# The low parts of the projections' weights: VectorE and GpSimd side by side, or VectorE alone

## The chip, the cores and the metric

The kernel runs on 8 cores of one Trainium2 chip. Each core computes the output of 128 of the 1024 latent tokens; nothing is exchanged between the cores. The metric is the device time in microseconds of the slowest core.

## The reference

One layer of a diffusion backbone, in float32, with two sub-layers. The first normalises the tokens, projects them with one wide weight, and runs two token mixers: a retention in both directions and a convolution branch. Each branch has its own output projection; the two are gated, added and projected once more. The second sub-layer (PEER) takes 16 of 16384 experts per head for 8 heads, each expert one row of `expert_u` and one of `expert_v`.

```python
def _mixer(h, w_in, log_gamma, w_ret_o, conv_w, conv_b, conv_norm_g, conv_norm_b, w_conv_o, w_out, rope, state_f, state_b):
    proj = h @ w_in
    q, k, v, g_ret, glu_a, glu_b, gate_a, gate_b = jnp.split(proj, IN_SPLITS, axis=-1)
    ...
    branch_a = (y * jax.nn.silu(g_ret)) @ w_ret_o
    ...
    branch_b = u @ w_conv_o
    merged = jax.nn.sigmoid(gate_a) * branch_a + jax.nn.sigmoid(gate_b) * branch_b
    return merged @ w_out
```

## The kernel before, in words

Four stages follow each other, each a function with a block of five engine programs: `normalise`, `attend` (keys, scores, convolution), `mix` (the rest of the first sub-layer, about 270 to 480 us in the profile) and `peer` (the experts, 480 us to the end).

**Products in two parts.** TensorE takes the operands of the products concerned here as a high and a low part. ScalarE copies a float32 tile to the rounded type (the high part, `st_hi`, line 188), and a subtraction raw minus high gives the low part (`st_lo`, line 200). Each product is then three matmuls (lines 252 to 254): high by high, high by low, low by high.

**The stream.** `Stream` moves all weights and tokens through SBUF in units of 128x2048 floats (1 MB). SP loads them in the order of a plan (`plan_units`), into 3 raw buffers, later 7, of which two lie in the tile `weights`. A unit's high and low parts are made in two halves of 128x1024, in a ring of four halves (`HALVES`), so those of two units fit. Before ScalarE writes a high half, TensorE has to have used the half four before it. A raw buffer is loaded again once the unit in it has been split.

**Kinds of units.** "pe" units aren't split. "both" units (the keys' weights, 4) and "split" units (pairs of token tiles, `x`, 10) are split by halves: GpSimd makes the low part of the first half, VectorE that of the second, 1024 columns each. "shared" units (20: `ga` and `gb` for the gates, `conv`, `ret` and `out` for the three output projections, four of each) are the change's concern: GpSimd makes the first 384 columns (`POOL_SHARE`) of each half and VectorE the other 640. Two semaphores count the finished pieces, one an engine; TensorE and SP wait for both.

**The order of the work in `mix`.** It is written out by hand (`MIX_ORDER`): g0-g2, x0-x3, g3, x4, ga0, ga1, x5-x7, v0, x8, v1, ga2, x9, ga3, gb0-gb3, v2, v3, conv0-conv3, ret0-ret3, out0, out2, out1, out3. All engines go through the same list, each in its own order of instructions. ScalarE and both subtracting engines work two units ahead: in the step of unit n they split unit n + 2. On VectorE the rest of a step follows behind that: the modulation of the token sums (`modulate`, lines 1219 to 1223; the last two steps of it behind the splits of gb0 and gb1), the variance of the convolution branch (`on_vector`, lines 279 to 287, in the step of ga2), the gating of y (line 1244, in the step of v3, behind the split of conv1) and the two merges (lines 1310 to 1320, in the steps of ret1 and ret3, behind the splits of ret3 and out2). A merged half is transposed by TensorE (line 1359, after ret2 and out0) and split again for the `out` units (lines 1077 and 1235, the latter reading PSUM). The last `out` units are followed by two norms; TensorE transposes h2, and `peer` begins.

**`peer`.** TensorE makes 8 queries (line 1689), with ScalarE copying each (line 1535). VectorE picks the experts of a head; GpSimd issues the gathers of the experts' rows (line 1570), 128 of 1 MB, with a ring of ten. ScalarE's first gelu (line 1551) stands behind its part in all eight queries; the ring moves on only from there.

Of the kernel before, what the change touches and what calls it, by code (L numbers as in the profile page):

```python
# [39 lines left out]
UNIT = 2048  # L40
# [44 lines left out]
def f32(ap):  # L85
    return ap.bitcast(F32)


class Stream:
# [6 lines left out]


    RAWS, MORE, HALVES = 3, 2, 4
    POOL_SHARE = 384

    def __init__(self, nc, p, parts, plan):
        self.nc = nc
# [36 lines left out]

    def lows(self, n, half):  # L140

        both = self.before(n, ("split", "both")) + 2 * self.before(n, ("shared",))
        if self.kinds[n] == "shared":
            return [both + half + 1] * 2
        return [both + 1, both + half]

    def wait_split(self, eng, n):
        self.wait_parts(eng, n, 1)
# [41 lines left out]
    def split_low(self, engine, eng, n, which):  # L190

        if not self.is_split(n):
            return
        shares = [(which, slice(0, UNIT // 2))]
        if self.kinds[n] == "shared":
            shares = [(half, (slice(0, self.POOL_SHARE), slice(self.POOL_SHARE, UNIT // 2))[which]) for half in range(2)]
        for half, at in shares:
            raw, hi, lo = self.places(n, half)
            eng.wait_ge(self.high, 2 * self.nth(n) + half + 1)
            engine.tensor_tensor(lo[:, at], raw[:, at], f32(hi[:, at]), ALU.subtract).then_inc(self.low[which], 1)  # L200

    def wait_parts(self, pe, n, half):
        for low, count in zip(self.low, self.lows(n, half)):
# [1639 lines left out]
```

## Time and profile before

| | us |
|---|---|
| median of 3 runs | 929.36 (929.29 to 929.62) |
| span of the profiled execution, its slowest core | 925.1 |
| TensorE matmuls busy | 735.2 (79%) |
| VectorE busy | 633.3 (68%) |
| GpSimd busy | 320.5 (35%) |
| ScalarE busy | 230.0 (25%) |
| line 200 on GpSimd | 84.7 in the raw buffers' 44 pieces |
| line 200 on VectorE | 60.1 in the raw buffers' 44 pieces |

Busy shares are averages over four stages with different limits. From about 560 us on the DMA engines are busy 98 to 99% of the time; in `mix` they aren't, and there the engines set the pace. What decides for the change is which wait ends last in `mix`, so the rows below are from single places of the trace.

### The profile page before, as it was taken

The numbers are of one execution on the slowest core, as the hardware profiler recorded it, in microseconds if no ns is written. First come the engines' busy times: TensorE is split into PE (matmuls) and PEld (weight loads), VectorE is DVE, ScalarE is ACT, GpSimd is POOL, SyncE is SP. The second block draws the span as 40 slices with busy tenths as digits, with TensorE's granted clock in tenths as the row PEclk, the third lists the DMA queues.
The fourth block names the chain that finished last, engine by engine and source line by source line (L and its number), as shares of the span: only waits on it lengthen the run. The fifth ranks groups of instructions, "written<-read, shape, count | busy, mean of one in ns | idle before, by whom it ended". The sixth has DMA issues, their size and how long they took to land. (4 is left out here: it accounts for less than half of the span.)

```text
span 925.1 us, 8281 instructions; the slowest of 8 cores (910.7 to 925.1 us)
## 1 busy us (share of the span) xinstructions
PE 735.2 (79%) x2700; PEld 462.3 (50%) x2700; DVE 633.3 (68%) x1401; ACT 230.0 (25%) x424; POOL 320.5 (35%) x246
## 2 busy tenths in 40 slices
PE   5768999999989789979887797949686665748664
PEld 0168888888866568757657743313232222213221
DVE  0084879898967986877858088576676858585544
ACT  0266312121213342566531111010101111010001
POOL 0023151634324761435524043525233332425310
PEclk9979999999998778878999777877879797979998
DMA  6965856565659764968936979999999999999993
GB/s 199 316 214 183 265 172 213 171 222 164 227 141 292 251 201 125 327 228 270 322 116 186 335 219 337 335 335 329 340 339 335 329 342 338 325 341 340 337 334 124
DMA packets 38343, 243.26 MB, mean 263 GB/s; under 512 B 6542, under 2 KB 6926, under 8 KB 10648
## 3 DMA queue, kind: packets, MB, share of 16 engines
q0 software_dynamic: 18432, 134.23, 43.2%
q1 hardware_dynamic: 18700, 103.24, 34.7%
q10 hardware_dynamic: 1168, 5.26, 1.7%
q8 instruction: 22, 0.36, 0.2%
q14 instruction: 21, 0.17, 0.1%
HBM read 242.14 MB, written 0.57 MB: 262 GB/s over the span
## 5 line engine op out<-in xcount | busy, mean ns | idle before, releaser
L1704 PE MATMUL pr_acc<-pr_row,pr_diagonal 128*128 128x512 f32 x512 | 272.0, 681 | 113.8 <-DVE pr_diagonal L1651 113.6
L1704 PEld LDWEIGHTS pr_acc<-pr_row,pr_diagonal 128*128 128x128 f32 x512 | 104.0, 214 | 281.3 <-DVE pr_diagonal L1651 171.7
L1570 POOL DMA_INDIRECT pr_row<-in_experts,pr_expert x128 | 140.6, 1098 | 275.7 <-PE pr_acc L1704 242.4
L1642 DVE SCALAR_TENSOR_TENSOR pr_row<-pr_row,h 128x1024 f32<-128x1024 f32 x128 | 156.6, 1224 | 85.3 <-DMA pr_row<-in_experts,pr_expert 85.0
L200 POOL TENSOR_TENSOR st_lo<-st_raw,st_hi 128x384 fp32r<-128x384 f32 (+1 forms) x44 | 84.7, 1932 | 89.0 <-ACT st_hi L188 88.7
L1551 ACT ACTIVATE pr_acts<-pr_dots 128x1 f32<-128x1 f32 x128 | 26.0, 203 | 313.9 <-DVE pr_row L1642 313.9
L1651 DVE TENSOR_SCALAR pr_diagonal<-ident,pr_acts,pr_gates 128x128 f32<-128x128 f32 x128 | 54.7, 428 | 59.7 <-ACT pr_acts L1551 59.3
L188 ACT ACTIVATE st_hi<-st_raw 128x1024 fp32r<-128x1024 f32 x58 | 59.5, 1053 | 83.2 <-DMA st_raw<-in_w_k 26.3
L200 DVE TENSOR_TENSOR st_lo<-st_raw,st_hi 128x640 fp32r<-128x640 f32 (+1 forms) x44 | 60.1, 1391 | 24.1 <-ACT st_hi L188 23.8
L586 DVE SCALAR_TENSOR_TENSOR conv<-padded,taps,conv 128x128 f32<-128x128 f32 x240 | 72.1, 377 | 0.2
L811 DVE SCALAR_TENSOR_TENSOR at_total<-st_raw,c_silu,at_total 128x512 f32<-128x512 f32 x56 | 57.6, 1028 | 2.0
L252 PE MATMUL at_k_bank<-h_hi,st_hi 128*128 128x512 f32 x128 | 51.6, 403 | 0.0
L254 PE MATMUL at_k_bank<-h_hi,st_lo 128*128 128x512 f32 x128 | 50.7, 396 | 0.0
L253 PE MATMUL at_k_bank<-h_lo,st_hi 128*128 128x512 f32 x128 | 50.7, 396 | 0.0
L252 PE MATMUL mx_z_bank<-st_hi,mx_w_hi 128*128 128x512 f32 x80 | 36.6, 458 | 10.6 <-issue 6.6
L463 PE MATMUL n_row_bank<-st_raw,c_silu 128*2 128x512 f32 x64 | 30.6, 631 | 15.1 <-DMA st_raw<-in_w_mod 15.1
L912 PEld LDWEIGHTS at_k_bank<-own,st_raw 128*128 128x128 f32 x256 | 35.0, 190 | 6.3 <-issue 5.5
L912 PE MATMUL at_k_bank<-own,st_raw 128*128 128x160 f32 x256 | 36.8, 302 | 1.2 <-PE at_k_bank L254 1.2
L253 PE MATMUL mx_z_bank<-st_lo,mx_w_hi 128*128 128x512 f32 x80 | 35.5, 444 | 0.0
L254 PE MATMUL mx_z_bank<-st_hi,mx_w_lo 128*128 128x512 f32 x80 | 35.4, 443 | 0.0
L545 POOL TENSOR_TENSOR h_lo<-n_x,h_hi 128x512 fp32r<-128x512 f32 x8 | 11.2, 1399 | 68.4 <-ACT h_hi L409 68.4
L525 DVE TENSOR_TENSOR weights<-n_row_bank,weights 2x512 f32<-2x512 f32 x4 | 2.7, 679 | 43.6 <-PE n_row_bank L463 43.6
(270 smaller groups left out, 1115.9 us busy)
## 6 DMA issues: line engine op xcount, KB each, us to landing
st_raw<-in_w_mod_late SPq DMA_DIRECT2D x16, 1024.0 KB, 7.7
st_raw<-in_token_pairs SPq DMA_DIRECT2D x10, 1024.0 KB, 12.6
st_raw<-in_w_mod SPq DMA_DIRECT2D x8, 1024.0 KB, 9.5
st_raw<-in_w_glu SPq DMA_DIRECT2D x8, 1024.0 KB, 6.0
n_x<-in_tokens SPq DMA_DIRECT2D x10, 512.0 KB, 12.2
st_raw<-in_w_query SPq DMA_DIRECT2D x5, 1024.0 KB, 6.5
st_raw<-in_w_q SPq DMA_DIRECT2D x4, 1024.0 KB, 18.1
st_raw<-in_w_k SPq DMA_DIRECT2D x4, 1024.0 KB, 7.2
```

What stands on the lines that cost most here:

```text
L188: self.nc.scalar.activation(hi, raw, ACT.Copy).then_inc(self.high, 1)
L200: engine.tensor_tensor(lo[:, at], raw[:, at], f32(hi[:, at]), ALU.subtract).then_inc(self.low[which], 1)
L252: nc.tensor.matmul(out, s_hi, m_hi, start=start, stop=False)
L253: nc.tensor.matmul(out, s_hi, m_lo, start=False, stop=False)
L254: return nc.tensor.matmul(out, s_lo, m_hi, start=False, stop=stop)
L586: add = v.scalar_tensor_tensor(out=cv[:, j, :], in0=taken, scalar=taps[:, j, w:w + 1], in1=cv[:, j, :], op0=ALU.mult, op1=ALU.add)
L811: add = v.scalar_tensor_tensor(out=total[:], in0=w[:, j, :], scalar=c, in1=total[:], op0=ALU.mult, op1=ALU.add)
L912: mm = nc.tensor.matmul(pair[part][:, 0:WIN], w[:, k, part * P:(part + 1) * P], own[:, k, :], start=(k == 0), stop=(k == KT - 1))
L1570: nc.gpsimd.indirect_dma_start(rows[slot % RING], None, a["experts"], bass.IndirectOffsetOnAxis(ap=expert[:, slot:slot + 1], axis=0)).then ...
L1642: v.scalar_tensor_tensor(out=u, in0=u, scalar=1.0, in1=h2[:], op0=ALU.mult, op1=ALU.mult, accum_out=dots[:, slot:slot + 1]).then_inc(dotte ...
L1651: v.tensor_scalar(diagonal[slot % DIAGONALS][:], ident, acts[:, slot:slot + 1], gates[:, slot:slot + 1], ALU.mult, ALU.mult).then_inc(weig ...
L1704: nc.tensor.matmul(acc[half][:], diagonal[slot % DIAGONALS][:], rows[slot % RING][:, D + half * HALF:D + (half + 1) * HALF], start=(slot = ...
```

## The change

The constant for GpSimd's share goes. Shared units are now split by VectorE alone, in two pieces of 1024 columns each, and GpSimd passes them over. "both" and "split" units stay as they were. The counts that TensorE and SP wait for follow: a shared unit adds two to VectorE's count and nothing to GpSimd's.

```diff
-    POOL_SHARE = 384
...
     def lows(self, n, half):
 
-        both = self.before(n, ("split", "both")) + 2 * self.before(n, ("shared",))
+        pool, dve = self.before(n, ("split", "both")), self.before(n, ("split", "both")) + 2 * self.before(n, ("shared",))
         if self.kinds[n] == "shared":
-            return [both + half + 1] * 2
-        return [both + 1, both + half]
+            return [pool, dve + half + 1]
+        return [pool + 1, dve + half]
...
         if not self.is_split(n):
             return
-        shares = [(which, slice(0, UNIT // 2))]
+        halves = (which,)
         if self.kinds[n] == "shared":
-            shares = [(half, (slice(0, self.POOL_SHARE), slice(self.POOL_SHARE, UNIT // 2))[which]) for half in range(2)]
-        for half, at in shares:
+            halves = (0, 1) if which else ()
+        for half in halves:
             raw, hi, lo = self.places(n, half)
             eng.wait_ge(self.high, 2 * self.nth(n) + half + 1)
-            engine.tensor_tensor(lo[:, at], raw[:, at], f32(hi[:, at]), ALU.subtract).then_inc(self.low[which], 1)
+            engine.tensor_tensor(lo, raw, f32(hi), ALU.subtract).then_inc(self.low[which], 1)
```

## Rows read from the trace of the kernel before

**Rows 1.** Cores: span and mean granted TensorE clock of four of the eight.
```profile
core 0: 925.1 us, clock 0.884
core 1: 924.6 us, clock 0.884
...
core 5: 910.7 us, clock 0.925
...
core 7: 924.0 us, clock 0.924
```

**Rows 2.** Chain that ended last, core 0: start us, us, what.
```profile
501.75 8.84 another core or an unknown queue
```

**Rows 3.** Timeline of ScalarE, first gelu, core 0, then core 5: start us, us, instruction.
```profile
532.40 0.20 ACT L1551 ACTIVATE pr_acts<-pr_dots 128x1 f32<-128x1 f32 x1
...
518.91 0.20 ACT L1551 ACTIVATE pr_acts<-pr_dots 128x1 f32<-128x1 f32 x1
```

**Rows 4.** Timeline of TensorE, core 0: in brackets the idle time before and its releaser.
```profile
401.06 0.77 PE L252 MATMUL mx_small<-st_hi,mx_own_hi 128*128 128x512 f32 x1 [4.07 <-DVE st_lo L200]
...
433.42 0.52 PE L252 MATMUL mx_small<-st_hi,mx_w_hi 128*128 128x512 f32 x1 [1.84 <-DVE st_lo L200]
...
451.75 0.69 PE L1359 MATMUL mx_t_bank<-ident,mx_z 128*128 128x128 f32 x4 [2.09 <-DVE mx_z L1320]
...
460.19 0.66 PE L1359 MATMUL mx_t_bank<-ident,mx_z 128*128 128x128 f32 x4 [0.63 <-DVE mx_z L1320]
...
464.26 0.47 PE L252 MATMUL mx_small<-st_hi,mx_w_hi 128*128 128x512 f32 x1 [0.61 <-POOL st_lo L200]
...
465.50 0.39 PE L254 MATMUL mx_small<-st_hi,mx_w_lo 128*128 128x512 f32 x1
```

**Rows 5.** Timeline of TensorE, core 7, first matmul of conv2.
```profile
439.32 0.77 PE L252 MATMUL mx_small<-st_hi,mx_w_hi 128*128 128x512 f32 x1 [3.93 <-DVE st_lo L200]
```

**Rows 6.** Timeline of VectorE, core 0: a piece of ga1, a half of a token unit.
```profile
331.58 0.82 DVE L200 TENSOR_TENSOR st_lo<-st_raw,st_hi 128x640 fp32r<-128x640 f32 x1 [2.27 <-ACT st_hi L188]
...
351.55 1.22 DVE L200 TENSOR_TENSOR st_lo<-st_raw,st_hi 128x1024 fp32r<-128x1024 f32 x1
```

**Rows 7.** Groups by line and form, VectorE, 300 to 485 us: busy us, mean ns.
```profile
L200 DVE TENSOR_TENSOR st_lo<-st_raw,st_hi 128x640 fp32r<-128x640 f32 x30 | 37.0, 1266 | 14.6 <-ACT st_hi L188 14.3
...
L1198 DVE SCALAR_TENSOR_TENSOR mx_s_parts<-weights,std,mx_s_parts 128x256 f32<-128x256 f32 x8 | 3.9, 485 | 0.3
```

**Rows 8.** Timeline of all engines at 399.3 us, core 0.
```profile
397.47 1.91 DVE L1223 SCALAR_TENSOR_TENSOR mx_z<-mx_row,mx_s_sums,mx_z 128x1024 f32<-128x1024 f32 x1
398.26 1.97 POOL L200 TENSOR_TENSOR st_lo<-st_raw,st_hi 128x384 fp32r<-128x384 f32 x1
399.30 1.61 DVE L200 TENSOR_TENSOR st_lo<-st_raw,st_hi 128x640 fp32r<-128x640 f32 x1
```

**Rows 9.** Timeline of GpSimd, core 0, the last two pieces of the stage.
```profile
465.68 3.15 POOL L200 TENSOR_TENSOR st_lo<-weights,st_hi 128x384 fp32r<-128x384 f32 x2
```

**Rows 10.** Timeline of VectorE, core 0, 383 to 463 us.
```profile
383.60 3.07 DVE L200 TENSOR_TENSOR st_lo<-st_raw,st_hi 128x640 fp32r<-128x640 f32 x2
...
388.82 0.98 DVE L286 SCALAR_TENSOR_TENSOR mx_root_c_y<-mx_root_c_y,mx_root_c_mean 128x128 f32<-128x128 f32 x1
389.84 0.29 DVE L287 SCALAR_TENSOR_TENSOR mx_root_c_rstd<-mx_root_c_y,mx_root_c_rstd 128x128 f32<-128x128 f32 x1
...
424.17 3.18 DVE L200 TENSOR_TENSOR st_lo<-st_raw,st_hi 128x640 fp32r<-128x640 f32 x2
...
428.61 3.93 DVE L1244 SCALAR_TENSOR_TENSOR mx_y<-mx_y,mx_root_y_rstd,mx_silu_g 128x256 f32<-128x256 f32 x4
...
450.21 0.68 DVE L1318 TENSOR_TENSOR h<-mx_small,mx_gate_a 128x512 f32<-128x512 f32 x1
...
462.46 0.83 DVE L200 TENSOR_TENSOR st_lo<-st_raw,st_hi 128x640 fp32r<-128x640 f32 x1 [0.25 <-ACT st_hi L188]
```

**Rows 11.** Timeline of ScalarE, core 0, last high part of ret3.
```profile
446.90 1.06 ACT L188 ACTIVATE st_hi<-st_raw 128x1024 fp32r<-128x1024 f32 x1 [0.28 <-PE mx_small L254]
```

## The prediction, made before the changed kernel was built or run

> **What bounds the kernel now.** I read the cores first. The profiled execution ends on core 0 at 925.1 us, core 1 and core 7 are within 1.1 us of it, core 5 is done at 910.7 [rows 1]. The measured time, 929.36 us, is 4.26 us above the profiled span; I carry that difference over unchanged. So the time falls only if cores 0, 1 and 7 all gain.
>
> Next the chain of work that ended last. It begins at 481 us, behind the stage that this change touches, and runs through the expert queries, a stall of 8.84 us before ScalarE's copy of the fifth query [rows 2], and then the gathers of the experts, which fill the DMA queues to the end. The first gelu (line 1551) starts at 532.40 on core 0 and at 518.91 on core 5, and their spans end 392.7 and 391.8 us later [rows 1, 3]. The last 392 us are a fixed block behind the first gelu: whatever the mixer stage gains or loses before 481 us moves the end by as much, as long as the stall keeps its length. The stall lies behind the first gathers, which move with the mixer too.
>
> Last the mixer stage itself (about 270 to 480 us). There TensorE has the work of three matmuls a product and waits little, but where it waits it waits for low parts or for what VectorE does behind them: 4.07 us at 401, 1.84 us at 433 (3.93 us at the same place on core 7), 2.09 us at 452, 0.63 us at 460, 0.61 us at 464 [rows 4, 5]. These waits are the path that sets the time of the stage. GpSimd is a third busy over the span and would seem a free helper for VectorE.
>
> **What the change removes.** Forty subtractions of 384 columns leave GpSimd (20 shared units, two halves each; units of w_gate_a, w_gate_b, w_conv_o, w_ret_o, w_out). The k units and the token units keep their half on GpSimd, and nothing changes before about 320 us nor in the expert stage's code.
>
> **What it adds.** VectorE's 40 pieces grow from 640 to 1024 columns. A full half on VectorE alone takes 1.22 us, seen in the token units; a 640 piece that starts first takes 0.82 us [rows 6]. So the naive price is 0.40 us a piece, 16 us of VectorE's time. But the 640 pieces don't take 0.82: the 30 in the raw buffers average 1.27 us [rows 7]. The reason shows where both engines are at work. GpSimd's piece at 398.26 takes 1.97 us, and VectorE's 640 piece that starts at 399.30 inside it takes 1.61 us, 0.8 longer than alone [rows 6, 8]. At the tail of the stage GpSimd's last two pieces, of 384 columns only, take 3.15 us [rows 9], so a half is ready every 1.6 us, although GpSimd does nothing else. The two don't work side by side, they take turns; one half costs the pair about 0.8 + 0.75 us against 1.22 for VectorE alone. VectorE's busy sum therefore stays about where it is: 40 times 1.22 is 49 us, against 51 for 40 pieces at the 1.27 mean.
>
> The Trainium skill (SBUF — State Buffer, "Who interferes with whom") says that VectorE and GpSimd share one port pair, an exclusive lock held for a whole instruction, and that a VectorE operation with two SBUF inputs needs it. By that rule the pieces are serial; the trace agrees with 1.61 and 1.97 us above. Against the change stands a remark in the Trainium skill (Perfetto Trace Analysis, "Optimizing Scalar/DVE Operations") that breaking up instructions may let work finish sooner where there are bubbles elsewhere. Without the lock it would hold here, and the change would cost the naive price, which is my slower rival.
>
> Other VectorE work with two SBUF inputs is held up as well: a 128x128 operation (line 286) took 0.98 us where its like beside it (line 287) took 0.29 [rows 10], a 128x1024 one (line 1223) 1.91 us [rows 8] against some 1.3 by its size (the 1024 columns of rows 6 take 1.22), and the four of line 1244, 128x256, took 3.93 us in all [rows 10], where operations of that form run at 0.485 us in this stage [rows 7]. This waiting goes, since GpSimd has nothing to do there.
>
> **The sum, along core 0's waits** (minus is earlier).
> - Unit ga1, near 332: VectorE was first there, 0.82 [rows 6] becomes 1.22, and the modulation behind it feeds TensorE's wait. +0.40.
> - Units ga3, gb0, gb1, 383 to 401: VectorE is busy without a break and TensorE waits for gb1. Two pieces in 3.07 become 2.45 (-0.62) [rows 10]; line 286 -0.69; line 1223 -0.60; the first piece of gb1 1.61 to 1.22 (-0.39). The pair of gb0 I leave as it is: one piece alone and one held up are 0.82 + 1.61 = 2.43, two full ones 2.44. Sum -2.30, less than the wait of 4.07, so all of it counts. The next unit finds VectorE as far ahead of before as TensorE is; its wait stays.
> - Unit conv2, 433: the pair of conv1 3.18 to 2.44 (-0.74), line 1244 3.93 to 1.94 (-1.99) [rows 10], first piece of conv2 +0.40: -2.33. TensorE waited 1.84 on core 0, so -1.84 there; core 7 with its 3.93 gets all of -2.33.
> - Unit ret3 and the merge behind it: VectorE does four pieces before the merge (line 1318) at 450.21 [rows 10]. The last high part ends at 446.90 + 1.06 = 447.96 [rows 11]; plus 1.22 that is 449.18. -1.03 of a wait of 2.09. Matmuls behind a long wait run slower for a while: the first takes 0.77 us behind 4.07 us of idling, 0.52 behind 1.84 [rows 4]. A wait cut to 1.06 may spare some four to six of these 0.25 us here, 0 to 1.3 us that I don't count, since core 1 lies only 0.5 behind and needn't have them.
> - Unit out2 and the second merge: the piece was alone, +0.40.
> - Tail, out1 and out3: four full pieces from 462.46 [rows 10] end at about 467.3, where GpSimd's last ended at 465.68 + 3.15 = 468.83 [rows 9]. The start is where VectorE starts on them now: its high part ends then, and the turned low parts before it stand on PSUM. TensorE then sets the pace: from the first to the sixth matmul of a half 1.24 us [rows 4], some 1.45 a half, so the last half starts at about 462.46 + 1.22 + 4.35 = 468.03 instead of some 468.88, right behind GpSimd's last piece. -0.85.
> Total 0.40 - 2.30 - 1.84 - 1.03 + 0.40 - 0.85 = -5.2 us. Core 1 becomes 924.6 - 5.2 = 919.4, core 0 919.9 or less with the sparing, core 7 924.0 - 5.7 = 918.3. I take 919.4 + 4.26 = 923.7 us.
>
> Hidden at no cost: GpSimd's idle time; the later low parts of units that lie two ahead in the ring of four halves; SP's loads, which wait for both low parts of a buffer's former unit. If one of those covers is thin, a piece costs up to 0.40 and is in the range. The waits on GpSimd's semaphore stay in the code, but count only older token units; no new wait is made.
>
> **Rivals.**
> - Slower: no turns are taken, the long pieces have another cause, and each piece on the path grows by 0.40. Six pieces in ga3 to gb1, three before conv2, one or two before each merge: 11 or 12 pieces, +4.6 us, 934 us. It decides if VectorE's pieces on the path measure over 1.4 us. The pairs in [rows 8, 9] against the piece alone in [rows 6] speak against it. 0.08.
> - A wash: the mixer gains, but the stall before the fifth query grows by as much. The row of 8.84 us names no releaser on the core [rows 2], so what sets its length isn't seen; core 5, 14 us ahead at the end and 13.5 at the first gelu [rows 1, 3], shows what such a delay is worth. A loss of 4 to 6 us there gives 928 to 930, 929 us. 0.13.
> - Half: ScalarE's high parts come next. They wait until TensorE has used the half four before; where TensorE's wait shrinks, ScalarE ends last. Only the tail, the merge and half of the rest stay: -2.6 us, 926.5 us. 0.20.
> - More: the stall shortens or the clock stays up. Core 7, later than core 0 in the mixer (its wait at 439 is core 0's at 433 [rows 4, 5]) and yet done 1.1 us before it, then sets the end: 918.3 + 4.26 = 922.5, with the clock's 1.3 us 921. It is the low end. 0.05.
> - The change doing nothing can be left out: the pieces are generated by this function alone.
>
> **How the numbers follow.** The forecast of 923.7 (922 to 926) has 0.54. A measurement tells 0.2%, 1.9 us, from no change. Faster by over that: forecast, half and more, 0.54 + 0.20 + 0.05 = 0.79. Within it: 0.13. Slower: 0.08. For 8 in 10 the range takes the forecast, the half case and the low end, and part of the wash: 919.5 to 929.
>
> **What would show it.** VectorE's 40 pieces of 1024 columns at a mean of 1.2 to 1.3 us; line 1244 near 0.45 us each and line 1223 of gb0's time near 1.3; TensorE's wait for gb1 near 2 us and for conv2 near 0 on core 0 and 1.6 on core 7; the transpose of h2 about 5 us earlier on every core; first gelu to end still 392 us. Wrong would be a first gelu that hasn't moved although the transpose of h2 has (the wash), pieces at 1.6 us (the slower rival), or TensorE's waits of the same length with high parts as their releaser (the half).

## The result, and the profile after

| | before | after |
|---|---|---|
| median, four runs each on one chip | 929.41 us (929.29 to 929.62) | 920.1 us (918.21 to 922.35) |
| ratio | | 0.989 (95% interval 0.9864 to 0.9915) |
| span of the profiled execution | 925.1 | 916.6 |
| VectorE busy / GpSimd busy | 633.3 / 320.5 | 622.3 / 268.3 |
| first matmul of ga0 to the transpose of h2, median of eight cores | 149.2 | 137.8 |

The change gains 9.3 us, against 5.7 predicted: the sign and the place are right, the size is not. 919.2 us, which is 0.989 of 929.41, lies 0.3 us below the range; the median of the four runs, 920.1, is 3.6 us below the forecast. Executions in which a die's granted clock fell are left out of the ratios and times here; where a chip showed them often, the interval is wide.

The cores of the profiled execution after [rows 1]:
```profile
core 0: 906.3 us, clock 0.934
core 1: 913.0 us, clock 0.938
core 2: 911.6 us, clock 0.928
core 3: 916.6 us, clock 0.933
core 4: 911.4 us, clock 0.916
core 5: 905.5 us, clock 0.911
```
Part 1 of the profile's page, after, has VectorE busy for less time than before although each of its 40 pieces grew from 640 to 1024 columns:
```profile
PE 702.5 (77%) x2700; PEld 442.2 (48%) x2700; DVE 622.3 (68%) x1401; ACT 230.0 (25%) x424; POOL 268.3 (29%) x206
```
The groups by line and form on VectorE, core 0, 300 to 485 us (busy us, mean ns), say why [rows 7]. Those of the second row are shared pieces only, at 1.22 us; the first row still holds token halves that meet GpSimd's. Over all eight cores each of the 320 shared pieces takes 1.21 to 1.23 us:
```profile
L199 DVE TENSOR_TENSOR st_lo<-st_raw,st_hi 128x1024 fp32r<-128x1024 f32 x37 | 45.7, 1264 | 13.8 <-ACT st_hi L187 13.3
...
L199 DVE TENSOR_TENSOR st_lo<-weights,st_hi 128x1024 fp32r<-128x1024 f32 x10 | 11.8, 1220 | 4.7 <-ACT st_hi L187 4.7
```
VectorE's timeline on core 0 after, at the places of [rows 6, 8, 10] (lines are one lower than before):
```profile
377.52 2.36 DVE L199 TENSOR_TENSOR st_lo<-st_raw,st_hi 128x1024 fp32r<-128x1024 f32 x2
...
382.04 0.29 DVE L285 SCALAR_TENSOR_TENSOR mx_root_c_y<-mx_root_c_y,mx_root_c_mean 128x128 f32<-128x128 f32 x1
382.36 0.29 DVE L286 SCALAR_TENSOR_TENSOR mx_root_c_rstd<-mx_root_c_y,mx_root_c_rstd 128x128 f32<-128x128 f32 x1
382.69 1.70 DVE L1266 TENSOR_TENSOR conv<-conv,mx_root_c_rstd 128x128 f32<-128x128 f32 x8
...
389.16 1.28 DVE L1222 SCALAR_TENSOR_TENSOR mx_z<-mx_row,mx_s_sums,mx_z 128x1024 f32<-128x1024 f32 x1
390.36 2.35 DVE L199 TENSOR_TENSOR st_lo<-st_raw,st_hi 128x1024 fp32r<-128x1024 f32 x2
...
417.04 1.67 DVE L1243 SCALAR_TENSOR_TENSOR mx_y<-mx_y,mx_root_y_rstd,mx_silu_g 128x256 f32<-128x256 f32 x4
418.63 4.63 DVE L199 TENSOR_TENSOR st_lo<-st_raw,st_hi 128x1024 fp32r<-128x1024 f32 x4
```
Two full pieces take 2.36 us where two shorter ones took 3.07; the 128x128 operation went from 0.98 to 0.29, the 128x1024 one (1223 before, 1222 after) from 1.91 to 1.28, the four of the gating of y from 3.93 to 1.67. One operation of the same kind was in the trace of before, and not in the prediction's sum: the eight of line 1267 (1266 after), which went from 2.53 to 1.70:
```profile
390.17 2.53 DVE L1267 TENSOR_TENSOR conv<-conv,mx_root_c_rstd 128x128 f32<-128x128 f32 x8
```
From the two pieces of ga3 to the first piece of gb1 VectorE takes 390.36 - 377.52 = 12.84 us instead of 399.30 - 383.60 = 15.70 [rows 8, 10].

TensorE's waits after, core 0, then that of conv2 on core 3 [rows 4, 5]:
```profile
391.73 0.76 PE L251 MATMUL mx_small<-st_hi,mx_own_hi 128*128 128x512 f32 x1 [3.01 <-DVE st_lo L199]
397.78 0.47 PE L251 MATMUL mx_small<-st_hi,mx_own_hi 128*128 128x512 f32 x1 [1.74 <-DVE st_lo L199]
...
420.00 0.47 PE L251 MATMUL mx_small<-st_hi,mx_w_hi 128*128 128x512 f32 x1 [0.83 <-DVE st_lo L199]
...
437.01 0.66 PE L1358 MATMUL mx_t_bank<-ident,mx_z 128*128 128x128 f32 x4 [0.94 <-DVE mx_z L1319]
444.20 0.66 PE L1358 MATMUL mx_t_bank<-ident,mx_z 128*128 128x128 f32 x4 [0.94 <-DVE mx_z L1319]
447.84 0.47 PE L251 MATMUL mx_small<-st_hi,mx_w_hi 128*128 128x512 f32 x1 [0.18 <-DVE st_lo L199]
...
424.32 0.47 PE L251 MATMUL mx_small<-st_hi,mx_w_hi 128*128 128x512 f32 x1 [0.81 <-DVE st_lo L199]
```
Cut into stretches by the first matmul of each unit in TensorE's timeline, with the median of eight cores for each (medians don't add up to the last line), the mixer reads as follows (the prediction's terms were read from core 0):

| from, to | before | after | difference | predicted |
|---|---|---|---|---|
| ga0, x5 | 9.95 | 11.7 | +1.75 | +0.40 |
| x5, ga2 | 39.0 | 37.4 | -1.6 | 0 |
| ga2, gb1 | 22.25 | 17.6 | -4.65 | -2.30 |
| gb1, conv0 | 24.25 | 22.9 | -1.35 | 0 |
| conv0, conv2 | 9.75 | 6.7 | -3.05 | -1.84 |
| conv2, ret0 | 9.0 | 7.4 | -1.6 | 0 |
| ret0, out0 | 13.8 | 12.9 | -0.9 | -1.03 |
| out0, transpose of h2 | 22.2 | 21.1 | -1.1 | -0.45 |
| ga0, transpose of h2 | 149.2 | 137.8 | -11.4 | -5.2 |

### The profile page after: what moved, and what is told of

It reads as the page before. It is cut to its first block, busy times and chain, and to the rows that moved or that the text cites. A ratio compares the mean times of both kernels' runs of the same rounds, so it can differ in the third digit from the quotient of the medians.

```text
span 916.6 us, 8241 instructions; the slowest of 8 cores (905.1 to 916.6 us)
## 1 busy us (share of the span) xinstructions
PE 702.5 (77%) x2700; PEld 442.2 (48%) x2700; DVE 622.3 (68%) x1401; ACT 230.0 (25%) x424; POOL 268.3 (29%) x206
## 4 chain that ended last, share of the span: by engine, by line
DMA 23%; PE 12%; DVE 7%; issue 4%; another core or an unknown queue 2%; POOL 1%; ACT 1%; DVEq 0%; POOLq 0%
DMA pr_row<-in_experts,pr_expert 23%; PE pr_acc L1703 8%; PE pr_q_bank L1688 3%; POOL pr_row L1569 1%; DVE pr_diagonal L1650 1%; PE pr_s_bank L1694 1%; DVE pr_hit L1621 1%; DVE pr_hit L1625 1%; DVE pr_found L1627 0%; DVE pr_rest L1592 0%; DVE pr_top_i L1600 0%; ACT pr_acts L1550 0%; DVE pr_top_i L1601 0%; DVE pr_cand_rest L1610 0%
## 5 line engine op out<-in xcount | busy, mean ns | idle before, releaser
L1703 PE MATMUL pr_acc<-pr_row,pr_diagonal 128*128 128x512 f32 x512 | 256.7, 644 | 133.2 <-DVE pr_diagonal L1650 133.2
L1569 POOL DMA_INDIRECT pr_row<-in_experts,pr_expert x128 | 145.0, 1133 | 359.9 <-PE pr_acc L1703 237.4
L1703 PEld LDWEIGHTS pr_acc<-pr_row,pr_diagonal 128*128 128x128 f32 x512 | 97.4, 202 | 291.9 <-DVE pr_diagonal L1650 196.5
L1641 DVE SCALAR_TENSOR_TENSOR pr_row<-pr_row,h 128x1024 f32<-128x1024 f32 x128 | 156.5, 1223 | 90.0 <-DMA pr_row<-in_experts,pr_expert 89.7
L1650 DVE TENSOR_SCALAR pr_diagonal<-ident,pr_acts,pr_gates 128x128 f32<-128x128 f32 x128 | 57.9, 452 | 58.2 <-ACT pr_acts L1550 58.2
L199 DVE TENSOR_TENSOR st_lo<-st_raw,st_hi 128x1024 fp32r<-128x1024 f32 x44 | 58.8, 1360 | 21.7 <-ACT st_hi L187 21.2
L585 DVE SCALAR_TENSOR_TENSOR conv<-padded,taps,conv 128x128 f32<-128x128 f32 x240 | 68.6, 363 | 0.2
L199 POOL TENSOR_TENSOR st_lo<-st_raw,st_hi 128x1024 fp32r<-128x1024 f32 x14 | 39.7, 2840 | 69.9 <-ACT st_hi L187 69.9
L810 DVE SCALAR_TENSOR_TENSOR at_total<-st_raw,c_silu,at_total 128x512 f32<-128x512 f32 x56 | 54.3, 970 | 2.0
L251 PE MATMUL mx_z_bank<-st_hi,mx_w_hi 128*128 128x512 f32 x80 | 34.3, 429 | 17.3 <-DVE mx_z L1218 7.5
L868 PE MATMUL at_k_bank<-h_ctx,st_raw 128*128 128x256 f32 x128 | 30.4, 398 | 2.3 <-PEq L60 2.3
```

The lines of the kernel that those rows point to most:

```text
L199: engine.tensor_tensor(lo, raw, f32(hi), ALU.subtract).then_inc(self.low[which], 1)
L251: nc.tensor.matmul(out, s_hi, m_hi, start=start, stop=False)
L585: add = v.scalar_tensor_tensor(out=cv[:, j, :], in0=taken, scalar=taps[:, j, w:w + 1], in1=cv[:, j, :], op0=ALU.mult, op1=ALU.add)
L810: add = v.scalar_tensor_tensor(out=total[:], in0=w[:, j, :], scalar=c, in1=total[:], op0=ALU.mult, op1=ALU.add)
L1569: nc.gpsimd.indirect_dma_start(rows[slot % RING], None, a["experts"], bass.IndirectOffsetOnAxis(ap=expert[:, slot:slot + 1], axis=0)).then ...
L1641: v.scalar_tensor_tensor(out=u, in0=u, scalar=1.0, in1=h2[:], op0=ALU.mult, op1=ALU.mult, accum_out=dots[:, slot:slot + 1]).then_inc(dotte ...
```

## The experiments

Below, "the stretch" is that of the last line of the table. Ratios are to the kernel before, run on the same chip beside each kernel; the kernel before stood at 923.4 us beside the needless subtractions and memsets on GpSimd and the runs with one stage at a time, at 930.6 beside the first repeats, the first run with tokens and the first with matmuls, and at 945.5 to 946.2 beside the rest.

**Does GpSimd harm VectorE, and by what?** In the changed kernel, a needless subtraction on GpSimd at each of the 40 shared halves (lines added; the operands' shapes are left out):
```diff
+                        pool.wait_ge(stream.high, 2 * stream.nth(m) + half + 1)
+                        chain.step(g.tensor_tensor(dummy[:], ones[...], ident[...], ALU.subtract))
```


> The changed kernel, with one needless GpSimd subtraction of 128x384 added at each of the 40 shared halves: it reads two small constant buffers of SBUF, writes a scratch buffer, and nothing waits for it; the output stays as it was. VectorE still makes every shared low part alone. Theory of the turns (what was lost before is VectorE held up by any GpSimd subtraction that runs beside it): VectorE's 1024 pieces rise well above 1.22 us on the mean, TensorE's waits for gb1 and conv2 come back, the stretch from unit ga0 to the transpose of h2 goes from 138 us back to 145 to 151, and the time to 926 to 933 us. Rival (the loss before was that TensorE had to wait for two engines with different backlogs, and GpSimd's own work harms nobody): pieces stay at 1.2 to 1.3, the stretch at 138, the time at 918 to 922 us.

Ratio 1.0124 (1.0102 to 1.0145); the stretch is 157.6 us. Then the same with `g.memset(dummy[:], 1.0)`:

> The same, but GpSimd's added operation is a memset of 128x384 of scratch, which writes SBUF and reads none. If GpSimd's turn is taken by any operation of it, the time is that of the run with the subtraction (926 to 933 us). If only its reading of SBUF stands in VectorE's way (the Trainium skill, SBUF - State Buffer, "Who interferes with whom", has a VectorE operation with two SBUF inputs contend with GpSimd operations that read SBUF), the memsets cost nothing and it stays at 918 to 922 us.

913.76 and 912.56 us, 0.989 of 923.4 (two executions, so without an interval); the stretch is 138.0. Groups by line on VectorE and GpSimd, core 3, with subtractions:
```profile
L199 DVE TENSOR_TENSOR st_lo<-weights,st_hi 128x1024 fp32r<-128x1024 f32 x10 | 15.0, 1525 | 7.1 <-ACT st_hi L187 7.0
...
L1224 DVE TENSOR_TENSOR mx_z<-mx_z_bank,mx_row 128x512 f32<-128x512 f32 x8 | 5.1, 680 | 0.0
...
L1172 POOL TENSOR_TENSOR mx_dummy<-ones,ident 128x384 f32<-128x384 f32 x40 | 65.8, 1644 | 62.6 <-ACT st_hi L187 61.2
```
and with memsets:
```profile
L199 DVE TENSOR_TENSOR st_lo<-weights,st_hi 128x1024 fp32r<-128x1024 f32 x10 | 11.8, 1217 | 4.7 <-ACT st_hi L187 4.7
...
L1224 DVE TENSOR_TENSOR mx_z<-mx_z_bank,mx_row 128x512 f32<-128x512 f32 x8 | 5.1, 682 | 0.8 <-issue 0.8
...
L1172 POOL MEMSET mx_dummy<- 128x384 f32 x40 | 16.7, 418 | 86.3 <-ACT st_hi L187 86.2
```
Nothing waits for either, so only the engines' meeting can cost time ("held", below, is an operation that lasts longer for it). The subtractions bring back the held pieces and the four gatings of y at 3.9 us:
```profile
434.71 3.91 DVE L1249 SCALAR_TENSOR_TENSOR mx_y<-mx_y,mx_root_y_rstd,mx_silu_g 128x256 f32<-128x256 f32 x4
434.97 4.50 POOL L1172 TENSOR_TENSOR mx_dummy<-ones,ident 128x384 f32<-128x384 f32 x4 [2.50 <-ACT st_hi L187]
```
The memsets leave the pieces as they were (1217 against 1216 to 1220 ns). Over all cores the mean of the 320 shared pieces is 1.67 us beside the subtractions and 1.22 beside the memsets, none of these over 1.23. And VectorE's operations with one input in PSUM (line 1224) stay at 0.68 us in both. By the Trainium skill (SBUF — State Buffer, "Who interferes with whom") a VectorE operation with two SBUF inputs contends only with a GpSimd operation that reads SBUF; these rows agree with both halves of it. The expected size was too small: 157.6 us is 8 us above the kernel before. VectorE makes the full pieces here as well, and that they account for the 8 us is an argument, not measured by itself.

With `g.tensor_copy` of 384 columns, one SBUF input:

> The changed kernel, with a needless copy of 128x384 on GpSimd at each of the 40 halves: one read of SBUF instead of two (the subtraction) or none (the memset). If it is the length of GpSimd's reading operation that VectorE waits for: VectorE's 1024 pieces in the raw buffers rise to 1.4 to 1.6 us (1.35 with memsets, 1.71 with subtractions), ratio to the kernel before 0.993 to 1.006, less harm than the subtraction's 1.0124. If a one-input operation of GpSimd does not take turns with VectorE: as with memsets, 1.35 us and a ratio near 0.989.

Ratio 0.9898 (0.9814 to 0.9982), the stretch 141.8, the shared pieces at 1.36 us on the mean of all cores. A one-input read holds VectorE too, for less; the time can't be told from that of the memsets. From the timeline of the tile, core 3, duration ns min/median/max; the spread is GpSimd's own share of the meeting:
```profile
L1172 POOL TENSOR_TENSOR mx_dummy<-ones,ident x40: 995/1869/2057, 321.8 to 479.4; 128x384 f32<-128x384 f32 x40
```
```profile
L1172 POOL COPY mx_dummy<-ident x40: 502/1380/2673, 339.4 to 482.3; 128x384 f32<-128x384 f32 x40
```

**The same needless work on VectorE**, behind its shared pieces:
```diff
+                        chain.step(v.tensor_tensor(dummy[:], ones[...], ident[...], ALU.subtract))
```


> The changed kernel, with the same needless subtraction of 128x384 as in the run on GpSimd, 40 times, but made by VectorE itself, behind each pair of shared halves; nothing waits for it and the output stays as it was. It takes some 0.5 us alone (a 128x512 of this kind takes 0.68), 20 us of VectorE's time in all. Theory (VectorE's order of work, not TensorE's waits, sets the pace of the gates and of conv; GpSimd's subtraction of 1.64 us each holds VectorE for longer than it would need to do the work itself): slower than the changed kernel, by 8 to 16 us, but faster than the run with the same subtractions on GpSimd (1.0124 of the kernel before): ratio to the kernel before 0.997 to 1.008. Rival (VectorE has slack beside TensorE): ratio 0.988 to 0.993.

Ratio 1.0097 (1.0063 to 1.0132), slower than expected; the stretch is 151.5 to 158.9 us on cores 4 to 7, at mean clocks of 0.89 to 0.90. So VectorE has little slack in the mixer, and 384 columns cost the kernel about the same on the idle engine (1.0124, 1.0102 to 1.0145) as on the busy one. That is the case for the change.

**One stage at a time.** The kernel before, with only the gates' eight units, then only the twelve of conv, ret and out, made by VectorE alone:
```diff
-            plan += [(..., "pe" if name in ("g", "v") else "shared")]
+            plan += [(..., "pe" if name in ("g", "v") else "alone" if name in ("ga", "gb") else "shared")]
```


> The kernel before, with the change made for the eight gate units (ga, gb) alone; the twelve units of conv, ret and out stay shared between VectorE and GpSimd. The traces of before and after differ by +1.75 us up to unit x5, by -5.5 from there to gb1, and by some -7 from gb1 to the transpose of h2. If the gain is local (each stage gains what its own pieces no longer wait), this takes the first two: -3.7 us in the mixer, some 925.5 to 926.5 us. If the gain comes all at once (the clock, or one wait that ends last), it is near 929 or near 920 us.

> The other part: the kernel before with the change made for the twelve units of conv, ret and out alone, gates shared. If the gain is local: ga0 to gb1 as before, then -7 us up to the transpose of h2, some 922.5 to 924 us; with the run on the gates it adds up to the whole gain of 9.3 us. If the gain is all at once, near 929 or near 920 us.

0.9943 (0.9921 to 0.9964) and 0.9943 (0.9925 to 0.9962): 5.3 us each, 10.6 together, against 10.2 for the memset run on that chip, which has the whole change. The gain in time is local and adds up (in the stretch it is 6.6 and 6.8 us, together more than the 11.4 of both). With the gates alone, ga0 to x5 is 11.7 us, x5 to ga2 36.9 and ga2 to gb1 17.6, as after; with the outputs alone it is 9.95, 39.7 and 21.45, as before, and then 6.7 from conv0 to conv2.

**Does the part behind the mixer move?**

> The kernel before, unchanged, profiled on the chip of these runs, so that its trace can be laid beside theirs. If the block behind the first gelu is the same whatever the mixer does, the time from the first gelu to the end is the same here as in the changed kernel on this chip, on the median of the cores. If the change lengthened it (as the profile of after, 394.3 against 393.1 us on the mean of eight cores, seems to show), it is some 1 to 2 us shorter here.

> The changed kernel, unchanged, on the same chip. Its four times fell in two groups (918.2 to 918.4, 921.8 to 922.4). Ratio to the kernel before 0.987 to 0.991. From unit ga0 to the transpose of h2 138 us against 149, on the median of the cores.

930.69 us (median of the kernel before there 930.6), and for the changed kernel 917.51 and 919.32 us, some 0.987 of it (two executions, without an interval). From the first gelu to the end is 394.6 us before and 395.1 after on the mean of eight cores, with single cores anywhere between 390.7 and 398.0; in the two profiles of the section above it was 393.1 and 394.5. A growth of 0.5 to 1.5 us isn't told apart from that scatter, and it is small beside the first gelu, which comes 9.9 us earlier on the mean (526.4 to 516.6).

**Are slow matmuls behind a wait part of it?** Behind a long wait 512 columns come every 0.43 us, TensorE's lower level of 1.2 GHz, elsewhere every 0.23. Core 2 before, first matmuls of conv2:
```profile
433.64 0.77 PE L252 MATMUL mx_small<-st_hi,mx_w_hi 128*128 128x512 f32 x1 [3.92 <-DVE st_lo L200]
434.21 0.63 PE L253 MATMUL mx_small<-st_lo,mx_w_hi 128*128 128x512 f32 x1
434.63 0.63 PE L254 MATMUL mx_small<-st_hi,mx_w_lo 128*128 128x512 f32 x1
435.06 0.63 PE L252 MATMUL mx_small<-st_hi,mx_w_hi 128*128 128x512 f32 x1
```
From ga0 to h2 the time without TensorE's gaps is 124.5 us before and 118.0 after (medians of eight cores), so more than half of the stretch's gain seemed to be clock. The kernel before, with needless matmuls in its waits:
```diff
+    KEEP_BUSY = {("x", 5): 12, ("gb", 1): 12, ("conv", 2): 6}
...
+                for _ in range(KEEP_BUSY.get((name, i), 0)):
+                    nc.tensor.matmul((z_bank if name == "conv" else t_bank)[0][:], own_hi[:, 0, :], own_hi[:, 0:4, :], start=True, stop=True)
```


> The kernel before, with needless matmuls of 512 columns on TensorE ahead of its three long waits: 12 ahead of unit x5, 12 ahead of gb1, 6 ahead of conv2. They read own_hi, write a bank that nobody reads then, and are to lie inside the waits of 4.2, 4.3 and 3.9 us (1.8 on two cores); the output stays as it was. VectorE and GpSimd do what they did, so the low parts come when they came. Theory (part of the gain was matmuls that run at the slower clock behind a long wait; matmul time without the gaps is 125.2 us from ga0 to h2 before and 118.8 after): the stretch loses 2 to 5 us, and the time falls by as much, to a ratio of 0.995 to 0.998. Rival (all of the gain is the waits themselves, and the clock follows something else): ratio 0.999 to 1.002.

Ratio 0.9992 (0.9968 to 1.0017). That is where the rival puts it; a gain of over 3 us is excluded, one of 2 isn't. TensorE's timeline, core 3 of this run:
```profile
395.89 2.90 PE L1417 MATMUL mx_t_bank<-mx_own_hi 128*128 128x512 f32 x12
400.37 0.47 PE L252 MATMUL mx_small<-st_hi,mx_own_hi 128*128 128x512 f32 x1 [1.58 <-DVE st_lo L200]
407.04 0.77 PE L252 MATMUL mx_small<-st_hi,mx_own_hi 128*128 128x512 f32 x1 [3.63 <-DVE st_lo L200]
```
The matmuls of gb1 now run at full speed, and the wait for gb2 is 3.63 us where it was 0.60 (core 0 of the kernel before on that chip). VectorE sets the pace; a slow matmul only fills a wait. Where VectorE is not behind, the clock does count: conv2 to ret0 falls from 9.1 to 6.6 or 8.1 us on cores 0 to 3. The stretch loses 1.4 us on the median of eight cores (149.6 to 148.2), which the time can't show; cores 4 to 7 of this run are at a granted clock of 0.81, which comes into that median. In the changed kernel:

> The changed kernel with needless matmuls of 512 columns inside TensorE's waits: 18 ahead of x5, 6 ahead of gb1, 4 ahead of gb2, 2 ahead of conv2. If VectorE sets the pace there, as the same in the kernel before suggests (0.9992; gb1's matmuls at full speed, and the wait for gb2 longer by as much): the same as the changed kernel within 0.2%. If slow matmuls behind the waits are on the path: 1 to 3 us less than the changed kernel.

Ratio 0.9916 (0.989 to 0.9943), against 0.9895 (0.986 to 0.9929) for the changed kernel beside it. No gain is seen.

**Number of pieces or their length?** `POOL_SHARE = 128` in the kernel before:

> The kernel before, with GpSimd's share of each shared half cut from 384 to 128 columns (VectorE 896 instead of 640). If the harm goes with the length of GpSimd's operations, a third of it is left: the stretch from ga0 to the transpose of h2 at 139 to 144 us, ratio to the kernel before 0.990 to 0.995. If each instruction of GpSimd costs the same whatever its size: little is gained, ratio 0.996 to 1.000. If sharing does help as long as the share is small: below the changed kernel, under 0.987.

> The kernel before with GpSimd's share cut to 128 columns, once more, since the run before it stood among executions with low clocks (0.9856, interval 0.9754 to 0.9957) though its stretch from ga0 to h2 was as short as the changed kernel's (137.5 us). If the harm goes with the time that GpSimd's operation holds VectorE, and 128 columns hold it no longer than the 128 columns save: the same as the changed kernel within 0.3%. If each of GpSimd's pieces still costs VectorE something that was hidden by the low clock: 0.992 to 0.996.

> The changed kernel beside the three below, for a ratio under the same conditions: 0.987 to 0.991, from ga0 to the transpose of h2 some 138 us.

0.9856 (0.9754 to 0.9957), then 0.9908 (0.9887 to 0.9928) against the changed kernel's 0.9895; the stretch is 137.5, then 139.3 where the changed kernel beside it has 141.5. GpSimd's 128 columns cost about what they save: a third of the share left is neither a third of the harm nor a gain. The mean of VectorE's 896-column pieces in the raw buffers is 1.19 us on core 3, close to the 1.22 of a full one.

**The rest of GpSimd's work.** The token units on VectorE too, then all low parts of the mixer (of the first, one of the changed lines; the counts follow):
```diff
-        if self.kinds[n] == "shared":
+        if self.kinds[n] in ("shared", "split"):
```


> The changed kernel, with the low parts of the ten token units made by VectorE alone too; GpSimd keeps the low parts of the mixing weights, of own and of the k units. In the profile of after the wait for unit x5 grew from 4.2 to 5.9 us, and the two VectorE operations ahead of it (lines 1221 and 1222) took 3.3 us each beside GpSimd's two token halves of 5.7 us together. Theory (turns): without these halves lines 1221 and 1222 fall to 1.3 to 1.8 us, the wait for x5 falls to 3 us or less, and the token stage gains 2 to 4 us more: ratio to the kernel before 0.982 to 0.987. Rival (in this stage VectorE's sum of work is the limit, and ten more halves of 1.22 us on it cost 12 us of its time): the stretch from x5 to gb1 grows by 3 us or more, ratio 0.989 to 0.995.

> The changed kernel with the token units' low parts on VectorE as well, once more with more rounds: its mixer, from the first matmul of g0 to the transpose of h2, was 189 us against 194 to 195, but its time only 2.5 us below the changed kernel's. If the end follows the mixer: 0.982 to 0.985. If what the mixer gains is given back behind it: 0.986 to 0.989.

> The changed kernel, with every low part of the mixer made by VectorE: the token units, the mixing weights (128x2048 and 128x512, twice) and own (128x1024). GpSimd does nothing in the mixer. In the run with the token units alone lines 1197 and 1222 still stood beside GpSimd's long pieces (8.8 us for seven of 0.49, 4.23 for one of 1.28). Theory (turns everywhere): these fall to 3.6 and 1.3, the token stage starts some 2 us earlier, ratio to the kernel before 0.980 to 0.986. Rival (VectorE is now the bound of the token stage as well; seven microseconds of long pieces on it, ahead of the parts that TensorE waits for, cost more than the turns): ratio 0.987 to 0.993.

Tokens: 0.987 (0.9827 to 0.9913), then 0.989 (0.9851 to 0.9928). Core 3 of the first, VectorE ahead of x5, then x5's first matmul:
```profile
334.22 1.23 DVE L1221 TENSOR_TENSOR mx_z<-mx_z,h 128x1024 f32<-128x1024 f32 x1
335.48 1.28 DVE L1222 SCALAR_TENSOR_TENSOR mx_z<-mx_row,mx_s_sums,mx_z 128x1024 f32<-128x1024 f32 x1
336.68 3.49 DVE L199 TENSOR_TENSOR st_lo<-st_raw,st_hi 128x1024 fp32r<-128x1024 f32 x3
...
338.04 0.77 PE L251 MATMUL mx_z_bank<-st_hi,mx_w_hi 128*128 128x512 f32 x1 [5.59 <-DVE st_lo L199]
```
The held operations are free, as the theory said, but x5 waits nearly as long (5.59 against 5.92 us on core 3): its low parts, which GpSimd made beside the modulation, now stand behind it in VectorE's order. From the first matmul of g0 to h2 the run has 189 us against 194.4, but its time, 916.7 against 918.4 us (medians of three executions and of two), is not told apart from the changed kernel's; in the second pair the stretch is 197.4 against 197.6 and the ratio 0.989 against 0.9895. With everything on VectorE (928.8 and 930.95 us, 0.983 of 946.2, without an interval) lines 1197 and 1222 fall as expected (here 1185 and 1210, 485 and 1284 ns), but ga0 to x5 is 13.6 us. That ratio lies in the range of its theory, but the changed kernel was not run on that chip beside it, so this version stays open. No version is shown to beat the changed kernel.

## Why the prediction was wrong in size

**The mechanism is shown.** The engines take turns where both read SBUF; VectorE's pieces measure 1.22 us, as predicted, and the naive price of 0.40 a piece isn't paid where GpSimd stood beside it. The slower rival wanted pieces over 1.4, and there is none. The wash fell: the first gelu moved with the mixer. The 4.26 us that were carried from span to time became 3.5. The half rival fell: no wait for a high part took the place of one for a low part in the gates or outputs.

**The step that failed first is the choice of core 0 as the path.** Its waits, and those of core 1, are no sample of the other six. Windows of 345 to 375 us (us, PE busy, granted clock, DMA share, GB/s), core 0 before, then core 2 before:
```profile
345.00:375.00 30.00, 30.00 (x128) 0.81 0.49 148
```
```profile
345.00:375.00 30.00, 29.18 (x140) 1.00 0.47 138
```
Cores 0 and 1 ran at 0.81 from the gates' first units to v3 (0.80 to 0.81 in 330 to 340 and in 412 to 425 us too), except behind waits; their matmuls come 0.26 us apart, those of the others 0.23. That is a property of the execution: after, it is cores 4 and 5 (0.81 in the same window), in the further profiles 4 and 5 before and 6 and 7 after. On such a pair of cores VectorE's delay is partly covered by slower matmuls: conv2's wait is 1.84 us there and 3.92 to 3.94 on the six others. The prediction had core 7's 3.93 and put it down to core 7 alone; cores 2 and 3, which ended at 923.7 and 922.6 us, were not looked at. The stretch from conv0 to conv2 fell by 3.1 on the six, and by 1.9, as predicted, only at 0.81.

Laid beside each other at like clocks, ga0 to the transpose of h2 (us; the mean of the two cores, the median of the six) shows the step plainly:

| cores | before | after | difference |
|---|---|---|---|
| at 0.81: 0 and 1 before, 4 and 5 after | 147.34 | 141.18 | -6.16 |
| the other six | 149.42 | 137.22 | -12.20 |
| repeat, at 0.81: 4 and 5 before, 6 and 7 after | 148.01 | 141.95 | -6.06 |
| repeat, the other six | 149.62 | 136.38 | -13.24 |

So the sum of -5.2 us was within 1 us for cores at 0.81, and less than half of what the others gain. Even its signs are there on core 4 after: no wait for conv2, and a wait for gb1 of 1.59 us, where 4.07 - 2.30 = 1.77 was forecast:
```profile
398.15 0.52 PE L251 MATMUL mx_small<-st_hi,mx_own_hi 128*128 128x512 f32 x1 [1.59 <-DVE st_lo L199]
```
The time gained less than 12 us because the slowest core sets it. Of the four runs of the changed kernel, the two at 918.2 and 918.4 us have no two neighbours among cores 0 to 3 with a mean clock under 0.92, and the two at 921.8 and 922.4 have such a pair there, at 0.906. From h2 to the first gelu cores 0 to 3 take 52 to 56 us before and after, cores 4 to 7 only 43 to 45, so a late pair there would end last. That this makes the two groups fits these four but isn't shown: in the repeat one run at 917.5 us has such a pair on cores 0 and 1.

**The sum ga3 to gb1 was undersized.** -2.30 became -4.65 from ga2 to gb1, and -3.1 at 0.81. VectorE's part of it is -2.86 on core 0: the two pieces of ga3 -0.71, line 286 -0.69, line 1223 -0.63, as in the working, and line 1267 -0.83, which was left out although its row stood between two that were used. The 0.39 for the first piece of gb1 fell away; both pieces of gb1 together took 2.35 before and after. On other cores line 279 was held as well:
```profile
381.51 2.46 DVE L200 TENSOR_TENSOR st_lo<-st_raw,st_hi 128x640 fp32r<-128x640 f32 x2 [0.59 <-ACT st_hi L188]
...
384.21 0.72 DVE L279 TENSOR_SCALAR mx_root_c_mean<-mx_chan_mean 128x128 f32<-128x128 f32 x1
...
397.91 2.35 DVE L200 TENSOR_TENSOR st_lo<-st_raw,st_hi 128x640 fp32r<-128x640 f32 x2
```
(core 2 before; line 279 is at 0.23 after). VectorE took 397.91 - 381.51 = 16.40 us there, 3.56 more than after. The remaining microsecond of the stretch lies ahead of these pieces, where ga2 to ga3 fell from 10.0 to 9.0 on the median (8.5 on four cores); at 0.81 it stayed at 9.55.

**Stretches taken at nothing moved, on the six.** x5 to ga2 gained 1.6 and gb1 to conv0 1.35. conv2 to ret0 gained 1.6, which is the clock term that the prediction allowed for the merge alone: some ten matmuls at 0.43 behind a wait of 3.9 us, none behind one of 0.81. The run with matmuls in that wait gets 1.0 to 2.5 in that stretch on cores 0 to 3. At 0.81 these three moved by -0.4, +0.3 and -0.2 us.

**The loss was undersized too.** Unit ga1 was priced +0.40; ga0 to x5 lost 1.75. GpSimd, no longer busy with pieces of ga1, starts its two token halves earlier, and they fall on line 1221:
```profile
329.35 3.37 DVE L1221 TENSOR_TENSOR mx_z<-mx_z,h 128x1024 f32<-128x1024 f32 x1
```
(core 0 after; it was 1.98 before, +1.39, and with the +0.40 of the longer piece that is 1.8, as measured on core 0). The run with copies bears it out: with GpSimd kept busy at ga1, the halves start 4.2 us behind ga0's first matmul, as before, and not 3.6; the same operation takes 1.59 us and ga0 to x5 is back at 9.95.

**Right within 0.7 us on the median:** the merge and ret units (-0.9 against -1.03; at 0.81 it was -1.9), the second merge and the tail (-1.1 against -0.45), and that the end follows the mixer.

## What to carry to other kernels

Before sharing elementwise work between VectorE and GpSimd, look in the trace for VectorE operations of one form with two durations: where the long ones lie beside a GpSimd operation that reads SBUF, the helper can cost what it saves or more, and it also holds operations that have nothing to do with the shared work. Look at single operations before you blame a helper for a group's mean: on core 3 the 128x256 form of line 1198 (1203 in the runs with needless work) rises from 0.485 to 0.75 us before the change and beside the needless subtractions, but only since one of the group's eight takes 2.59 us, begun as a token half of GpSimd (2.39 us) was under way, and every version but those with tokens on VectorE makes that half. Sum the held time along the limiting engine's own order, every operation of it, and not along the waits of the engine that it feeds: a wait shows what is left after slower matmuls have filled it. Price such a sum on several cores, and check each one's granted clock in that window first.

## What the hardware showed that I had not expected

- GpSimd's memsets of 128x384, 0.42 us each, run beside VectorE at no cost that shows (40 of them, the means of VectorE's largest groups within 15 ns of the changed kernel's), while subtractions of the same size turn a gain of 1.1% into a loss of 1.2%.
- In both profiled executions one pair of neighbouring cores had a granted clock of 0.81 from 345 to 375 us beside others at 0.97 to 1.00, and it was not the same pair; in the profile of the kernel before with matmuls in its waits it was all of cores 4 to 7.
- A wait that was filled with matmuls kept TensorE at full speed and gave the time back at the next wait, 3.63 us for 0.60.
